# First stage of an eight-core hybrid decoder layer: deeper row buffers, a second x buffer, six row sums on TensorE, and an intermediate held in PSUM

### Which function is being tuned?

```python
# D_MODEL 1024, SEQ 2048, one layer
mod = (c @ w_mod[l] + b_mod[l])[:, None, :]
shift, scale, gate = jnp.split(mod.astype(jnp.float32), 3, axis=-1)
h = (_standardize(x) * (1.0 + scale) + shift).astype(dt)
proj = h @ w_in[l]
...
o_a = _stick_breaking(...)      # from q_a, k_a, v_a: 8 heads of 64, strictly causal
o_b = _hgrn2(...)               # from q_b, f_b, i_b: gated recurrence, 4 heads of 128
y_c = post_c * _short_conv(pre_c * u_c, conv_w[l]) * jax.nn.silu(z_c)
merged = (jax.nn.sigmoid(g_a) * (y_a @ w_branch[l, 0]) + jax.nn.sigmoid(g_b) * (y_b @ w_branch[l, 1])
          + jax.nn.sigmoid(g_c) * (y_c.astype(dt) @ w_branch[l, 2]))
y = (merged @ w_out[l]).astype(jnp.float32)
x = (_standardize(alpha * x + (1.0 + gate) * y) * ln_g[l] + ln_b[l]).astype(dt)
```

### Which lines change?

- Eight buffers for the w_mod blocks instead of three, in memory that chunk 2's h takes later; the second group of x has its own buffer, in memory that chunk 3's h takes later. The second group is loaded after block m = 11, the third as soon as chunk 0 has been turned.
- The first six blocks (k = 0, 1, 2) are stored the other way round in DRAM, and their sums are made by TensorE: eight matmuls with a moving tensor of one column for each. The other ten stay on VectorE.
- c is loaded as one row and as a column; TensorE spreads the row over the partitions, and ScalarE copies it out of PSUM. c, its column and b_mod are loaded from ScalarE's queue; mask and lower_bounds come later.
- Normalisation works in steps of two or four tiles, shared between ScalarE and VectorE.
- For chunks 0 to 2 ScalarE writes the scaled and shifted value (T) over its PSUM bank, then copies it to the high part; VectorE subtracts that from PSUM for the low part. GpSimd has no part in these chunks. Chunks 3 and 4 are as before.
- Three turns of chunk 1 come inside the last k of chunk 0's products, one behind them, and the other four in products 4 and 5.
- VectorE does all four low parts of the first two units' weights (GpSimd did two).

```diff
+IN_PSUM = 3
+N_IN_PSUM = IN_PSUM * KD
+SECOND_X_AT = 11
+ON_PE = 3
...
+LN_STEPS = [range(0, 2), range(2, 4), range(4, 8), range(8, 12), range(12, 14), range(14, 16)]
+BY_DVE = (2, 5, 7, 9, 11, 13, 15)
...
-        hp_hi = sb("hp_hi", [P, KD, PRE_T], F32R)
-        hp_lo = sb("hp_lo", [P, KD, PRE_T], F32R)
+        hp = [[sb(f"hp{c}_{part}", [P, KD, 512], F32R) for part in ("hi", "lo")] for c in range(2)]
...
+        with nc.sbuf_tensor("a_wm", [P, 8, D], F32) as wm_all:
+            pass
+        hp.append([sb(f"hp2_{part}", [P, KD, 512], F32R) for part in ("hi", "lo")])
+        with nc.sbuf_tensor("a_x1", [P, 4, D], F32) as x1:
+            pass
+        hp.append([sb(f"hp3_{part}", [P, KD, CHUNKS[LAST_PRE][1]], F32R) for part in ("hi", "lo")])
...
-        wm = [ev[0][:].rearrange("p a b -> p (a b)"), ev[1][:].rearrange("p a b -> p (a b)"),
-              left[:].rearrange("p a b -> p (a b)")[:, 0:KD * P]]
+        wm = [wm_all[:, j, :] for j in range(8)]
...
+        c_one, c_col = left[:].rearrange("p a b -> p (a b)")[:, 0:D], sb("c_col", [P, KD])
...
+        def normal_for(c):
+            return min(4 * c + 4, 4 * LAST_PRE + 2 + 2 * (c - LAST_PRE)) if c >= LAST_PRE else 4 * c + 4
...
             def load_x(c):
-                after(sp, turned, KD * c)
+                if c > 1:
+                    sp.wait_ge(turned, KD if c == 2 else KD * c)
                 for t in group(c):
-                    sp.dma_start(xt[:, t % 4, :], x[t * P:(t + 1) * P, :]).then_inc(x_loaded[t % 4], 16)
+                    sp.dma_start(x_tile(t), x[t * P:(t + 1) * P, :]).then_inc(x_loaded[x_slot(t)], 16)
             def load_mod(m):
-                after(sp, wm_used, m - 2)
-                sp.dma_start(wm[m % 3], w_mod[(m % 2) * KD + m // 2]).then_inc(wm_loaded[m % 3], 16)
+                if 0 <= m - len(wm) < BY_PE:
+                    sp.wait_ge(rows_done, m - len(wm) + 1)
+                else:
+                    after(sp, wm_used, m - len(wm) + 1 - BY_PE)
+                sp.dma_start(wm[m % len(wm)], w_mod[(m % 2) * KD + m // 2]).then_inc(wm_loaded[m % len(wm)], 16)
             load_x(0)
-            sp.dma_start(c_row, par["c"][0].partition_broadcast(P)).then_inc(c_loaded, 16)
-            for tile, src in ((b_col[:], "b_mod"), (mask[:], "mask"), (lbt[:, 0, :], "lower_bounds")):
-                sp.dma_start(tile, par[src]).then_inc(par_loaded, 16)
             for m in range(MOD):
                 load_mod(m)
                 if m == 1:
                     load_piece(0)
-                if m == 2:
                     load_piece(1)
                 if m == 7:
                     load_piece(2)
                     load_piece(3)
-            for c in range(1, LAST_PRE + 1):
-                load_x(c)
-                if c == 2:
-                    load_piece(4)
-                    load_piece(5)
+                if m == SECOND_X_AT:
+                    load_x(1)
+            load_x(2)
+            for tile, src in ((mask[:], "mask"), (lbt[:, 0, :], "lower_bounds")):
+                sp.dma_start(tile, par[src]).then_inc(rest_loaded, 16)
+            load_piece(4)
+            load_piece(5)
+            load_x(3)
             load_piece(6)
             load_piece(7)
...
             def turn_x(c, k):
                 m = KD * c + k
                 if k == 0:
-                    pe.wait_ge(xhat_done, 4 * min(c, LAST_PRE) + 4)
-                after(pe, h_part, m - 3)
+                    pe.wait_ge(xhat_done, normal_for(c))
+                if m == 3:
+                    pe.wait_ge(mod_ready, ON_PE)
+                if m < N_IN_PSUM + 4:
+                    after(pe, h_lo_done, m - 3)
+                else:
+                    pe.wait_ge(h_part, m - 3 - N_IN_PSUM)
                 for i, t in enumerate(tiles(c)):
-                    mm = nc.tensor.transpose(turn_bank(m)[:, i * P:(i + 1) * P], xt[:, t % 4, k * P:(k + 1) * P], ident[:])
+                    mm = nc.tensor.transpose(turn_bank(m)[:, i * P:(i + 1) * P], x_tile(t)[:, k * P:(k + 1) * P], ident[:])
                 mm.then_inc(turned, 1)
...
+            def c_broadcast():
+                pe.wait_ge(ones_made, 1)
+                pe.wait_ge(c_loaded, 32)
+                for half in range(2):
+                    nc.tensor.matmul(acc[half][:], ones[0:1, :], c_one[0:1, half * 512:(half + 1) * 512], start=True, stop=True
+                                     ).then_inc(c_rows, 1)
+            def sum_rows(k):
+                for m in (2 * k, 2 * k + 1):
+                    pe.wait_ge(wm_loaded[m], 16)
+                    for i in range(KD):
+                        mm = nc.tensor.matmul(turn_bank(3)[:, m:m + 1], wm[m][:, i * P:(i + 1) * P], c_col[:, i:i + 1],
+                                              start=i == 0, stop=i == KD - 1)
+                    mm.then_inc(rows_done, 1)
+            def first_group(k):
+                if 1 <= k < ON_PE:
+                    sum_rows(k)
+                return {ON_PE - 1: [(0, 3), (0, 4), (0, 5)], ON_PE: [(0, 6)], ON_PE + 1: [(0, 7)],
+                        KD - 1: [(1, 0), (1, 1), (1, 2)]}.get(k, [])
+            c_broadcast()
+            sum_rows(0)
             pe.wait_ge(ident_made, 2)
-            for k in range(4):
+            for k in range(3):
                 turn_x(0, k)
-            products(range(WB), lambda k: (0, k + 4) if k < 4 else None)
-            for k in range(4):
-                turn_x(1, k)
-            products(range(WB, WB + 2), lambda k: (1, k + 4) if k < 4 else None)
+            pe.wait_ge(c_ready, 2)
+            products(range(WB), first_group)
+            turn_x(1, 3)
+            products(range(WB, WB + 2), lambda k: [(1, k + 4)] if k < 4 else [])
...
+            def broadcast_c():
+                for half in range(2):
+                    act.wait_ge(c_rows, half + 1)
+                    nc.scalar.activation(c_row[:, half * 512:(half + 1) * 512], acc[half][:], ACT.Copy).then_inc(c_ready, 1)
+            def roots(s):
+                act.wait_ge(ve_done, s + 1)
+                nc.scalar.activation(std[:, columns(s)], ve[:, columns(s)], ACT.Sqrt).then_inc(std_done, 1)
+            def normalise(s):
+                act.wait_ge(shift_done, s + 1)
+                for t in LN_STEPS[s]:
+                    if t not in BY_DVE:
+                        nc.scalar.activation(x_tile(t), x_tile(t), ACT.Identity, scale=rstd[:, t % 4:t % 4 + 1],
+                                             bias=shift[:, t % 4:t % 4 + 1]).then_inc(xhat_done, 1)
...
-                nc.scalar.activation(h(0, c, k), turn_bank(m)[:, 0:CHUNKS[c][1]], ACT.Identity, scale=mod[:, 1, k:k + 1],
-                                     bias=mod[:, 0, k:k + 1]).then_inc(h_hi_done, 1)
+                if c < IN_PSUM:
+                    nc.scalar.activation(turn_bank(m)[:], turn_bank(m)[:], ACT.Identity, scale=mod[:, 1, k:k + 1],
+                                         bias=mod[:, 0, k:k + 1]).then_inc(y_done, 1)
+                    act.wait_ge(y_done, m + 1)
+                    nc.scalar.activation(h(0, c, k), turn_bank(m)[:], ACT.Copy).then_inc(h_hi_done, 1)
+                else:
+                    nc.scalar.activation(h(0, c, k), turn_bank(m)[:, 0:CHUNKS[c][1]], ACT.Identity, scale=mod[:, 1, k:k + 1],
+                                         bias=mod[:, 0, k:k + 1]).then_inc(h_hi_done, 1)
...
+            act.dma_start(c_one[0:1, :], par["c"]).then_inc(c_loaded, 16)
+            act.dma_start(c_col[:], par["c_col"]).then_inc(c_loaded, 16)
+            act.dma_start(b_col[:], par["b_mod"]).then_inc(par_loaded, 16)
+            broadcast_c()
+            for s in range(2):
+                roots(s)
+                normalise(s)
             for k in range(KD):
                 modulate(0, k)
-                if k == 2:
+                if k == 0:
+                    split(0)
+                    split(1)
+                if k == 3:
                     split(2)
                     split(3)
-            roots(1)
-            normalise(1)
+                if k == 5:
+                    roots(2)
+                    normalise(2)
+            modulate(1, 0)
+            modulate(1, 1)
...
                 if n in MODULATE_AT:
+                    store(n - 1)
                     for k in range(KD):
                         modulate(MODULATE_AT[n], k)
...
-                if n > 2:
+                if n > 2 and n not in MODULATE_AT:
                     store(n - 1)
...
+                if kind == "k" and b < 2 and c == LAST_PRE - 1:
+                    roots(4 + b)
+                    normalise(4 + b)
...
             def modulation(k):
-                for m in (2 * k, 2 * k + 1):
-                    sum_mod(m)
-                dve.wait_ge(wm_used, 2 * (k + 1))
-                if k == 0:
-                    dve.wait_ge(scale_bias, 1)
-                nc.vector.tensor_tensor(mod[:, :, k], sums[:, k, :], b_col[:, 0:MOD].rearrange("p (a k) -> p a k", a=2)[:, :, k], ALU.add
```

(141 more changed lines are left out.)

23 lines of the change are left out of this document (9 added, 14 removed).

### What did one profiled run look like?

How to read it: one execution, slowest core, us unless ns; L and a number is a source line. 1 busy time by engine, 2 the same in 40 slices (tenths; PEclk the granted TensorE clock), 3 DMA queues, 4 the chain that set the end, 5 groups by cost and what they waited for, 6 DMA issues and landing times. The chain is left out here.

```text
span 826.0 us, 13566 instructions; the slowest of 8 cores (807.1 to 826.0 us)
## 1 busy us (share of the span) xinstructions
PE 763.5 (92%) x5472; PEld 720.1 (87%) x5472; DVE 451.2 (55%) x631; ACT 317.4 (38%) x512; POOL 264.6 (32%) x264
## 2 busy tenths in 40 slices
PE   1678899999999999999999999899899999999986
PEld 1557688999999889998899899898899999999986
DVE  4686554322333332013320079969687888788587
ACT  3215224421213113121121133235487777777441
POOL 0352022310301122011120257610367676788120
PEclk9977788888899999999999999999999999999999
DMA  8762652465522202001020265585478696693471
GB/s 256 244 239 86 195 172 84 121 235 168 183 99 94 61 1 64 2 4 62 1 64 1 56 234 171 152 218 153 123 174 200 157 221 162 179 206 102 153 255 52
DMA packets 52846, 111.53 MB, mean 135 GB/s; under 512 B 4912, under 2 KB 26416, under 8 KB 51760
## 3 DMA queue, kind: packets, MB, share of 16 engines
q1 hardware_dynamic: 38960, 90.74, 38.0%
q10 hardware_dynamic: 13824, 19.93, 7.3%
HBM read 89.68 MB, written 18.87 MB: 131 GB/s over the span
## 5 line engine op out<-in xcount | busy, mean ns | idle before, releaser
L84 PE MATMUL a_acc<-w_hi,a_hp_hi 128*128 128x256 f32 x448 | 131.4, 293 | 0.0
L84 PE MATMUL a_acc<-w_lo,a_hp_hi 128*128 128x256 f32 x448 | 129.5, 289 | 0.0
L84 PE MATMUL a_acc<-w_hi,a_hp_lo 128*128 128x256 f32 x448 | 129.4, 289 | 0.0
L76 POOL TENSOR_TENSOR w_lo<-w_raw,w_hi 128x1024 fp32r<-128x1024 f32 x27 | 68.3, 2529 | 188.4 <-ACT w_hi L70 188.4
L84 PE MATMUL a_acc<-a_hp_hi,w_hi 128*128 128x512 f32 (+1 forms) x256 | 104.0, 406 | 4.3 <-POOL a_hp_lo L706 4.3
L84 PE MATMUL a_acc<-a_hp_lo,w_hi 128*128 128x512 f32 (+1 forms) x256 | 99.5, 389 | 0.0
L84 PE MATMUL a_acc<-a_hp_hi,w_lo 128*128 128x512 f32 (+1 forms) x256 | 99.3, 388 | 0.0
L1801 POOL TENSOR_TENSOR c_hit<-c_hit,c_left 128x512 f32<-128x512 f32 (+1 forms) x64 | 75.3, 1179 | 44.5 <-DVE c_left L1670 43.0
L84 PEld LDWEIGHTS a_acc<-w_hi,a_hp_hi 128*128 128x128 f32 x448 | 88.6, 198 | 0.0
L84 PEld LDWEIGHTS a_acc<-w_hi,a_hp_lo 128*128 128x128 f32 x448 | 88.6, 198 | 0.0
L84 PEld LDWEIGHTS a_acc<-w_lo,a_hp_hi 128*128 128x128 f32 x448 | 88.4, 197 | 0.0
(11 more groups left out here) (242 smaller groups left out, 1865.0 us busy)
## 6 DMA issues: line engine op xcount, KB each, us to landing
w_raw<-in_w_all SPq DMA_DIRECT2D x66, 512.0 KB, 5.6
a_arena<-in_x SPq DMA_DIRECT2D x16, 512.0 KB, 7.8
values<-a_ev ACTq DMA_DIRECT2D x32, 256.0 KB, 2.0
b_raw<-in_w_all SPq DMA_DIRECT2D x16, 512.0 KB, 4.4
keys<-a_ev ACTq DMA_DIRECT2D x24, 256.0 KB, 3.3
a_ev<-in_w_mod SPq DMA_DIRECT2D x11, 512.0 KB, 6.0
a_arena<-in_w_mod SPq DMA_DIRECT2D x8, 512.0 KB, 4.3
k_hl<-keys SPq DMA_DIRECT2D x8, 512.0 KB, 7.9
```

Source lines behind the costliest of these rows:

```text
L76: return engine.tensor_tensor(w["lo"][unit % 2][:, cols], w["raw"][place][:], w["hi"][unit % 2][:, cols].bitcast(F32), ALU.subtract)
L84: mm = nc.tensor.matmul(out, a, b, start=start and n == 0, stop=stop and n == 2)
```

### How fast was the old version?

| | us |
| --- | --- |
| time before, median of 3 runs | 820.86 |
| lowest and highest of them | 818.05, 822.04 |
| time of the profiled execution | 827.71 |
| span of its slowest core (core 5) | 826.0 |
| span of core 1, with clock | 822.0, 0.979 |
| span of core 5, with clock | 826.0, 0.951 |

### Faster or slower?

The edit cost 1.9% of the run time.

The changed kernel took 840.15 us (median of 5 runs, 829.51 to 847.49) against 820.86 us before; the ratio is 1.019, with a 95% interval of 1.014 to 1.025. Run again beside other kernels it took 842.76 us, ratio 1.027 (1.024 to 1.031). It is slower, by 2 to 3%.

What follows compares the result with a forecast made beforehand. Bounds: w_mod blocks arriving just in time until about 60 us, then the third x group. 7 + 3.7 + 2 - 1.5 is about 11 us on core 5, taken as 12 overall: 808.5 us, range 801.5 to 815.

Steps and rivals of the forecast that it cites:

- what TensorE sums is mostly hidden behind the loads: Chunk 0, up to the last modulation: block loads set its time, so TensorE's sums save mostly nothing there; no size given.
- The bound by loads: Before chunk 1: 28 blocks at 2.1 us each, none waiting for a buffer, so the last modulation comes at about 58 us.
- The start of chunk 1: Chunk 1's matmuls begin near 65 instead of 72.13 us, the second x group being normalised earlier: 7 us gained.
- The rest of chunk 1: Up to chunk 2's turns: third x group in time gains 3.7 and 2 us, less 1.5 us for ScalarE.
- ScalarE's second pass: Chunk 2: about 1.5 us for each k where TensorE needs 1.2; 1 to 2 us lost, 1.5 in the sum.
- the gain from the third group: Ahead of chunk 2: loaded about 20 us earlier, it removes 3.7 us idle and slow matmuls worth some 2 us.
- The strongest way to the other side: Denser start brings the lower clock to more cores for longer: 12 us more, near 825 us; slower overall had 0.03.

### Why was the prediction wrong?

Forecast were 808.5 us (801.5 to 815) and a faster kernel; the changed kernel takes 840 to 843 us.

- **The main cause: six row sums moved to TensorE.** The prediction held that what TensorE sums is mostly hidden behind the loads, and put the cost of moving the sums at nothing. That step failed. The sums of k = 1 and 2 stand in TensorE's order behind the products of k = 0 and 1, and these wait for the low part of their k, which waits for the modulation. VectorE, whose own sums come behind TensorE's in its order, stood 7.07 and 9.12 us for them; modulation 2 was ready at 46.10 us on core 7 (29.8 us before), the last sum began at 73.68 us, and chunk 0's last product was taken by ScalarE at 92.4 us in the mean instead of 77.8 (ended by TensorE at 82.9 instead of 65.1). With all sixteen sums back on VectorE, the later turns of chunk 0 in their old places and the rest of the change kept, it was taken at 78.6 us (ended at 69.1), and the slowest of cores 4 to 7 took 818.5 us, against 820.4 us for the kernel before and 827 to 838 us for the changed kernel in its own runs. With the intermediate value in PSUM undone alone it took 836.6 us, and with the second x group normalised later 835.4 us, so undoing either brings nothing back. With the six sums left on TensorE but made ahead of all products it took 832 us: the place in the order is a part of the loss, TensorE's time for the sums another. Whether VectorE could have used its wait for its own ten sums was not tried.
- **The price of a sum, put at nothing.** Two sums cost TensorE 3.82 us near full clock (16 matmuls, each with two weight loads) and 6.99 us for the first pair, at the pace of the lower clock; all six took 14.9 us on core 7. VectorE makes two in 2.44 us (1.218 each). The Trainium skill, TensorE: Matmul & The Clock Gate, section LDWEIGHTS (loading the stationary operand), says that a weight load takes its number of columns over 1.2, in ns, whatever the rows. By that 32 loads of 128 columns are 3.4 us, an estimate from that page; the trace's 3.82 us near full clock is close to it.
- **Why nothing could be overtaken.** The same page of the Trainium skill, section Step-by-step: what each phase is for, says that matmuls stay in program order and only weight loads are pulled ahead. The trace agrees: the sums of k = 2 began at 41.93 us, right when the products of k = 1 were through, and show no wait for their blocks.
- **The bound by loads.** The prediction priced 28 blocks at 2.1 us each, none waiting for a buffer, so that the last modulation would come at about 58 us. On core 7 the queue of the loads stood 13.4 us for TensorE to free a w_mod buffer. Even so loads were not what ended it: from modulation 2 on VectorE waited for none. With the sums on VectorE the last modulation came at 60.1 to 61.6 us on cores 4 to 7, held by VectorE's own work. The figure was near, the reason was not.
- **The start of chunk 1, a second step that failed.** Forecast were 7 us from having the second x group normalised by the time chunk 0 ends. VectorE's 8.7 us for it now stand between the modulations, and TensorE waited 8.1 us for the low part behind them. Product 4, the first of chunk 1, began at 84.4 us in the mean instead of 70.5; with the sums back on VectorE it began at 70.5 us, no earlier than before the change. Normalised behind the last modulation, the group held up chunk 1 instead, and product 7 came no earlier.
- **The rest of chunk 1.** Forecast were 5.7 us from having the third x group in time, less 1.5 us for ScalarE's second pass. From the first matmul of product 4 to the end of product 7 TensorE took 31.2 us in the mean, 35.8 before; the 8.4 us that it stood ahead of chunk 2's turns on core 7 are gone. The net, 4.6 us against 4.2, came out, but by luck: with ScalarE's second pass undone the stretch from product 3 to 7 was 4 us shorter, so the pass was priced too low, and the gain from the third group must then have been too low by about as much.
- **The key stores, which the prediction left out.** With 15/16 of the stores of the keys' low parts left out, the changed kernel went from 1.027 to 1.004 of the time before, while the same cut took 0.65% from the kernel before. ScalarE waits for a buffer's store before it takes a product, and the next chunk's high parts stand behind that product, so TensorE's turns wait. In TensorE's own times the stretch from product 7, the last of chunk 1, to product 24 took 63.0 us on all cores with the stores cut, and 65.4 to 66.0 us in the mean and up to 70.8 us with them; before the change it took 65.5 us on the cores at full clock. So the mean is no worse than it was, but single cores fall behind, and the slowest core is what is timed: in its runs the changed kernel's cores ended 10 to 23 us apart, and with the stores cut 5 to 9. Why single stores take longer, 10 us for some pairs where the longest such wait was 7 us before, was not isolated. All eight cores of the changed kernel take product 7 within 6.4 us of each other (11.2 us before), so that they may write at the same time; that is argued, not shown. The losses by the stores and by the sums do not simply add up: with the stores cut in both kernels the changed one is still 1.1% slower, and with the sums on VectorE the loss is gone with all stores kept.
- **The strongest way to the other side** was named as a lower clock on more cores, near 825 us. In neither profile of the changed kernel did a core show the 0.81 level that cores 4 and 5 showed before. But the clock did matter in the first stretch: where the profile has the granted clock, it was half the full one for 20 to 27 us before product 3 (7 to 14 us before the change, on the six cores without the 0.81 level), as the products of k = 0 and 1 came in bursts between waits; from 20 to 40 us the mean was 0.78 on core 7. The kernel before began at the lower clock too: on core 5 its matmuls from 29.99 to 33.97 us came 0.43 us apart, against 0.23 at full clock, though the window from 20 to 40 us has 1.00. The twelve matmuls of k = 1 took 4.9 us, where they take 2.8 at full clock (0.23 each). That is inside the 15 us, not beside them.

### What carries over to other kernels?

Work that feeds a chain must not be put on the engine that the chain's end occupies, in its order behind that end: ask of each moved piece what stands before it in the new engine's queue and what that waits for, and only then what it costs there. A single VectorE pass over a 128 x 1024 tile (1.2 us) can be cheaper than the eight one-column matmuls that replace it (1.9 us near full clock, 3.5 us at half). And when stages are packed closer, look at the stores between them: a buffer that came free in an idle gap may then hold up the engine that also feeds the next stage. And measure a stretch on the engine that limits it: by the times at which ScalarE took the products, the stretch behind product 7 had lost 5 to 7 us, by TensorE's own times none in the mean.

### What did the hardware show beyond that?

- One-column matmuls with 128 x 128 weights in 4-byte floats each show as two entries with two weight loads, 16 matmuls as 32 entries: 0.12 us an entry near full clock (3.82 us), and 0.22 and 0.21 us in the first pair of sums (6.99 us) and in a stretch of 64 entries ahead of the products (13.65 us), at the pace of the lower clock.
- Three small loads of 4 to 12 KB, issued at 0.8 to 2.2 us beside the first x tiles, landed only 8.6 to 12 us into the kernel: TensorE waited 8.6 us for the column of c, and VectorE 11.0 us for the bias column ahead of its first statistics, which began at 12.1 us on core 7, and at 4.8 us before the change.
- Eight cores that run the same program on the same data sizes ended 5 to 9 us apart in four runs of the changed kernel with most low-part key stores left out, and 10 to 23 us apart in six runs with them. The kernel before stayed at 10 to 18 us, and at 10 to 16 us with the same cut.
